# Five more places for the late weights, shorter laps of the last split weights, and the first turns by halves

### What is the reference?

```python
# first block, all 256 tokens, D = 1024, D_FF = 2816
for i in range(2):
    m = diff_attention(h, ...) if i == 0 else short_gated_conv(h, ...)
    h = layer_norm(ALPHA * h + m, ln1_g[i], ln1_b[i])
    h = layer_norm(ALPHA * h + swiglu(h, w_gate[i], w_up[i], w_down[i]), ln2_g[i], ln2_b[i])
# second block
h = h + parallel_mixer(rms_norm_2(h), w_in, ...)        # mLSTM heads and stick-breaking heads
h = h + memory_cross_attention(rms_norm_2(h), rms_norm_2(mem), wq, wkv, wo)
# peer_ffn: 8 heads, best 16 of 128 x 128 product keys, per token 128 experts
q = (x @ wq).reshape(T, 8, 2, 128)
s = einsum('thpc,hpnc->thpn', q, subkeys)
s_top, i_top = top_k(s, 16)                             # per half, then 16 of the 256 sums
ub, vb = u[experts], v[experts]                         # rows of 1024 floats
act = gelu(einsum('cd,ced->ce', x, ub)) * softmax(best)
y = einsum('ce,ced->cd', act, vb)
```

### What was edited?

Places. The kernel has three more slots: `LATE_K` and `LATE_V` on the memory of `fH` and `fL`, which are free after the last down projection, and `MIXED` on that of `xm`. To make room the small tiles of the mixer are laid out anew. `own`, `wout`, `xq`, `xo` and `pq` are spread over other places, and some are fetched before the last chunks of `STREAM`. Of those, chunks from the third chunk of `win` on alternate between two sets of `raw`, `wH`, `wL` instead of three, so that `raw2`, `wH2` and `wL2` come free for `wout` sooner; the last two are split in two parts. `wH`, `wL` and all tiles above stand 64 bytes higher.

Turns. The input of the first feed-forward layer is transposed contraction half by contraction half (`K_FIRST`), as it already was for the other layers. The first product takes the halves of x one after the other. The cross attention's first memory chunks change banks.

Search. The first search reads its scores from PSUM, the copy to SBUF waits for it, and the first gathers of `u` don't wait for the second head's scores any more.

```diff
@@ places
-LAST = [n % NR for n in range(NCH - NR, NCH)]
-SPLIT_PLACES = [BESIDE + i for i in LAST] + [BESIDE + NR + NS * m + i for i in LAST for m in range(2)]
-PLACE = [0, 1, 2, 3, 0, 1, 2, 3, 0, 1] + SPLIT_PLACES + [2, 3, 0, 1] + SPLIT_PLACES[:4]
-SLOTS = BESIDE + NR + 2 * NS
+LATE_K, LATE_V, MIXED = range(BESIDE + NR + 2 * NS, BESIDE + NR + 2 * NS + 3)
+PLACE = [LATE_V, LATE_K, 0, 1] + [2, 3] + [6, MIXED, 9, 12] + [0, 1, 2, 3] + [4, 5, 7, 10] + [8, 11, 9, 12] + [6, 0, 2, 3] + [1]
+SLOTS = MIXED + 1
-    return 2 if n < 2 or name in HALVES or (name in STEADY and i < 1) else 1
+    return 2 if n < 2 or n >= NCH - 2 or name in HALVES or (name in STEADY and i < 1) else 1
-K_FIRST = (T_CIN, T_GU1, T_WIN)
+K_FIRST = (T_GU0, T_CIN, T_GU1, T_WIN)
+def raw_of(n):
+    w = n - mixer(WIN[0])
+    return n % NR if w < 2 else w % 2
+def raw_lap(n):
+    before = [m for m in range(n) if raw_of(m) == raw_of(n)]
+    return len(before) + 1, before[-1] if before else None
     raw += [sb("raw2", [P, CW])]
+    at[0] += 64
     wH = [sb(f"wH{i}", [P, CW], F32R) for i in range(NS)]
@@ tensor, the first product
-        def first_block():
...
+        def first_piece(kq, t):
             wh, wl = wH[0], wL[0]
+            ts = slice(t * P, t * P + P)
+            e.wait_ge(s_hi, HI[0] + kq + 1)
+            e.wait_ge(s_th, 4 * T_X + 2 * t + 1)
+            for m, (l, w) in enumerate(((xH, wh), (xL, wh), (xH, wl))):
...
+            if j == 0:
+                idle(3)
+            first_piece(0, j)
+        first_piece(1, 0)
+        first_piece(1, 1).then_inc(s_used, 1)
@@ scalar, split
-                e.wait_ge(s_raw[n % NR], 16 * (n // NR + 1))
-                if n >= NS:
-                    e.wait_ge(s_used, n - NS + 1)
+                lap, last = raw_lap(n)
+                e.wait_ge(s_raw[raw_of(n)], 16 * lap)
+                if last is not None:
+                    e.wait_ge(s_used, last + 1)
@@ scalar, the key scores
             e.wait_ge(s_mixp, MIX_P[f"f scores {hd}"])
+            if hd == 0:
+                e.wait_ge(s_found, 1)
@@ vector, route_first
-            e.wait_ge(s_sc, 1)
-            t = [step(e.max(tv[:, i, 0:8], sc[:, i, :])) for i in range(2)]
+            e.wait_ge(s_mixp, MIX_P["f scores 0"])
+            found = [ps[6][:, i * P:i * P + P] for i in range(2)]
+            t = [step(e.max(tv[:, i, 0:8], found[i])) for i in range(2)]
@@ gpsimd, the gathers
-        e.wait_ge(s_mixp, MIX_P["f scores 1"])
...
+                if i == 1:
+                    e.wait_ge(s_mixp, MIX_P["f scores 1"])
@@ sync, the order of fetches
-            if early in (0, 2, 4):
-                fetch_own(early // 2)
+            if early in (0, 2, 4, 6, 8):
+                fetch_own((2, 3, 4, 0, 1)[early // 2])
...
-        fetch_own(3)
-        for n in range(first("win") + NR, first("win") + NR + 2):
-            fetch(n)
+        fetch_own(5)
+        fetch(first("win") + NR)
+        fetch_own(6)
+        fetch(first("win") + NR + 1)
...
-        for n in range(BESIDE, BESIDE + 2):
+        for n in range(7, 10):
             fetch_own(n)
-        for n in range(first("win") + NR + 3, NCH):
-            fetch(n)
+        fetch(NCH - 2)
+        for n in range(10, 12):
+            fetch_own(n)
+        fetch(NCH - 1)
-        for n in [*range(BESIDE + 2, late), own_first("sk"), *range(late, own_first("sk"))]:
+        for n in [*range(12, late), own_first("sk"), *range(late, own_first("sk"))]:
```

More of the change, by code:

```diff
@@ L285, in build @@
     o = [OW]
+    vs = sb("vs", [P, 2, 512], off=o)
+    vm = sb("vm", [P, 2, 512], off=o)
+    OS = o[0]
     ct = sb("ct", [P, 8, 5], off=o)
@@ L289, in build @@
     selt = sb("selt", [4, 4, OT], off=o)
-    gO = sb("gO", [4, 2, OT], off=o)
     qp = [sb(f"qp{i}", [P, 2, S + 3], off=o) for i in range(2)]
[L292 to L299, removed]
     XM = o[0]
     xm = sb("xm", [P, 2, D], off=o)
+    gi_i = sb("gi0", [4, S], off=o)
+    assert o[0] <= OW + 4 * FT * S
+    LATE = OW + 4 * FT * S
+    o = [LATE]
+    km = sb("km", [P, 4, S], off=o)
+    sT, mT = (sb(n, [P, P], off=o) for n in ("sT", "mT"))
+    Wt, Pm = (sb(n, [P, S], off=o) for n in ("Wt", "Pm"))
+    PT = sb("PT", [P, 2, P], off=o)
+    assert o[0] == LATE + 4 * CW
+    OM = o[0]
+    ks = sb("ks", [P, 4, S], off=o)
+    g_f, g1, g2, gB, gmm, gng = (sb(f"gi{i}", [4, S], off=o) for i in range(1, 7))
     assert o[0] <= OWNED
@@ L321, in build @@
     qrs = sb("qrs", [P, 3, 2], off=o)
[L322 to L326, removed]
     xr = sb("xr", [P, D // 2], off=[o[0]])
     zq = sb("zq", [P, 2, S], off=o)
-    sT, mT = (sb(n, [P, P], off=o) for n in ("sT", "mT"))
-    assert o[0] <= OWNED
+    gO = sb("gO", [4, 2, OT], off=o)
+    assert o[0] <= H0 + 4 * 2 * D
     o = [OM]
     xnQ, xqO, pr, aO = (sb(n, [P, QW], off=o) for n in ("xnQ", "xqO", "pr", "aO"))
+    o = [LATE]
     xT, xqT, pT, aT = (sb(n, [P, 2, P], off=o) for n in ("xT", "xqT", "pT", "aT"))
-    assert o[0] <= OK
-    o = [OK]
+    o = [OW]
     qs, sc = (sb(n, [P, 4, P], off=o) for n in ("qs", "sc"))
@@ L345, in build @@
     prod = [sb(f"prod{i}", [P, D], off=o) for i in range(2)]
-    wk = [sb(f"wk{i}", [P, TOPK * TOPK], off=o) for i in range(4)]
     o = [OS]
@@ L361, in build @@
     oQ = sb("oQ", [P, QW], off=o)
-    assert o[0] <= OWNED
+    wk = [sb(f"wk{i}", [P, TOPK * TOPK], off=o) for i in range(4)]
+    assert o[0] <= LATE
     slots = [sb(f"slot{i}", [P, CW], off=[BESIDE_AT[i]]) for i in range(BESIDE)]
@@ L367, in build @@
     slots += [sb(f"slot{BESIDE + i}", [P, CW], off=o) for i in range(2)]
-    o = [OX]
-    slots += [sb(f"slot{i}", [P, CW], off=o) for i in range(BESIDE + 2, SLOTS)]
+    slots += [sb(f"slot{BESIDE + 2}", [P, CW], off=[OX])]
+    o = [OX + 4 * CW + 64]
+    slots += [sb(f"slot{i}", [P, CW], off=o) for i in range(BESIDE + 3, LATE_K)]
+    slots += [sb(f"slot{i}", [P, CW], off=[x]) for i, x in ((LATE_K, LATE), (LATE_V, OW), (MIXED, XM))]
     o = [BASE]
@@ L372, in build @@
     o = [OX]
-    rows_ += [sb(f"rows{i}", [P, D], off=o) for i in range(4, 2 * NB)]
-    assert o[0] <= OX + (SLOTS - BESIDE - 2) * 4 * CW
-    ub, vb = rows_[:NB], rows_[NB:]
+    rows_ += [sb(f"rows{i}", [P, D], off=o) for i in range(4, 6)]
+    o = [OX + 4 * CW + 64]
+    rows_ += [sb(f"rows{i}", [P, D], off=o) for i in range(6, 2 * NB)]
+    assert o[0] <= OX + (LATE_K - BESIDE - 2) * 4 * CW + 64
+    ub, vb = rows_[NB - 1:-1], rows_[-1:] + rows_[:NB - 1]
     half = [slice(0, 512), slice(512, D)]
@@ L426, in build @@
     s_log, s_iob = (sem(n) for n in ("s_log", "s_iob"))
+    s_found = sem("s_found")
     def low(n):
@@ L445, in first_cols @@
         def first_cols(n, bank, H, L, use):
-            wh, wl = wH[n % NS], wL[n % NS]
+            wh, wl = wH[raw_of(n)], wL[raw_of(n)]
             o = ps[bank][:, 0:S]
@@ L489, in blocks @@
             for c in range(begin, 2):
-                wh, wl = wH[(n + c) % NS], wL[(n + c) % NS]
+                wh, wl = wH[raw_of(n + c)], wL[raw_of(n + c)]
                 for kk in range(4):
@@ L518, in last_piece @@
             def last_piece(i, t):
-                wh, wl = wH[(n + i) % NS], wL[(n + i) % NS]
+                wh, wl = wH[raw_of(n + i)], wL[raw_of(n + i)]
                 c, ts = order[i], slice(t * P, t * P + P)
@@ L538, in piece @@
             def piece(i, t, kk, begin):
-                c, wh, wl = order[i], wH[(n + i) % NS], wL[(n + i) % NS]
+                c, wh, wl = order[i], wH[raw_of(n + i)], wL[raw_of(n + i)]
                 ts = slice(t * P, t * P + P)
@@ L614, in idle @@
                 e.matmul(ps[3][:, :], junk[:, 0:P], junk[:, 0:512], start=True, stop=True)
-        def first_block():
+        def first_piece(kq, t):
             wh, wl = wH[0], wL[0]
[L619 to L638, removed]
+            ts = slice(t * P, t * P + P)
+            e.wait_ge(s_hi, HI[0] + kq + 1)
+            e.wait_ge(s_th, 4 * T_X + 2 * t + 1)
+            for m, (l, w) in enumerate(((xH, wh), (xL, wh), (xH, wl))):
+                if m == 1:
+                    e.wait_ge(s_tl, 4 * T_X + 2 * t + 1)
+                if m == 2:
+                    weights(0, kq)
+                for k in (2 * kq, 2 * kq + 1):
+                    r = e.matmul(ps[t][:, :], l[:, k, ts], w[:, k * 512:k * 512 + 512], start=m == 0 and k == 0, stop=False)
+            return r
         e.wait_ge(s_eps, 1)
@@ L644, in tensor @@
         for j in range(2):
+            e.wait_ge(s_x[j], 16)
             for q in range(2):
-                e.wait_ge(s_x[j], 16)
                 for i in range(4):
@@ L650, in tensor @@
                 r.then_inc(s_tp, 1)
-            idle(3)
-        first_block()
+            if j == 0:
[3 more added lines that the diff above has]
+        first_piece(1, 1).then_inc(s_used, 1)
         whole(blocks(0, 0, (None, None), T_X, 1))
@@ L737, in att_fill @@
             next(k1)
+            yield
             mem_turn(0)
-            yield
             whole(k1)
@@ L752, in att_fill @@
                 if i < 2:
```

(56 more changed lines are left out.)

### What does the profiler show before the change?

The page is one execution under the profiler, slowest core; times in us unless marked ns, Lnnn a source line. Parts: engine busy times, 40 slices in busy tenths (PEclk is TensorE's granted clock), DMA queues, the critical chain, the costliest instruction groups (busy, mean ns, idle before and its releaser), DMA issues.

```text
span 861.5 us, 13759 instructions; the slowest of 8 cores (851.8 to 861.5 us)
## 1 busy us (share of the span) xinstructions
PE 766.3 (89%) x5694; PEld 658.6 (76%) x5694; DVE 465.8 (54%) x716; ACT 374.7 (43%) x567; POOL 212.5 (25%) x268
## 2 busy tenths in 40 slices
PE   7999999999999999999999999999999999513334
PEld 4877787999999888999899999988898876200001
DVE  4546553855555545687575555554485812574332
ACT  4466878644444434534464444443373721000001
POOL 0098758400000004200140000000202420255552
PEclk8999999999999999999999999999999999855555
DMA  7957424775555554565557555568557989699996
GB/s 237 302 159 195 142 99 147 224 267 189 195 192 190 209 199 151 197 245 196 193 154 245 191 196 194 172 232 289 191 198 233 339 293 340 221 314 322 336 313 229
DMA packets 33055, 192.33 MB, mean 223 GB/s; under 512 B 3884, under 2 KB 4432, under 8 KB 14944
## 3 DMA queue, kind: packets, MB, share of 16 engines
q1 hardware_dynamic: 22032, 152.51, 52.0%
q0 software_dynamic: 10816, 38.87, 14.1%
q10 hardware_dynamic: 144, 0.07, 0.0%
HBM read 191.30 MB, written 0.13 MB: 222 GB/s over the span
## 4 chain that ended last, share of the span: by engine, by line
PE 71%; DMA 12%; DVE 8%; ACT 6%; issue 3%; POOL 1%; SPq 0%; DVEq 0%; POOLq 0%; ACTq 0%
PE banks L552 15%; PE banks L475 13%; PE banks L474 13%; PE banks L476 13%; PE banks L502 7%; DMA rows<-in_eu,row 5%; DMA rows<-in_ev,row 3%; DMA slot<-in_pq 2%; PE banks L533 2%; ACT wH L1092 2%; PE banks L863 1%; DMA h<-in_x 1%; PE banks L464 1%; ACT Sm L1214 1%; PE banks L455 1%
## 5 line engine op out<-in xcount | busy, mean ns | idle before, releaser
L2158 POOL TENSOR_TENSOR wL<-raw,wH 128x256 fp32r<-128x256 f32 x184 | 143.9, 820 | 536.2 <-ACT wH L1092 536.2
L1509 DVE TENSOR_TENSOR wL<-raw,wH 128x2048 fp32r<-128x2048 f32 (+1 forms) x92 | 205.9, 2244 | 128.5 <-ACT wH L1092 128.5
L1092 ACT ACTIVATE wH<-raw 128x2048 fp32r<-128x2048 f32 (+1 forms) x125 | 216.8, 1745 | 77.6 <-PE banks L552 62.8
L474 PE MATMUL banks<-xH,wH 128*128 128x256 f32 x872 | 242.4, 278 | 0.0
L475 PE MATMUL banks<-xL,wH 128*128 128x256 f32 x872 | 242.4, 278 | 0.0
L476 PE MATMUL banks<-xH,wL 128*128 128x256 f32 x872 | 242.4, 278 | 0.0
L474 PEld LDWEIGHTS banks<-xH,wH 128*128 128x128 f32 x872 | 165.2, 189 | 0.0
L475 PEld LDWEIGHTS banks<-xL,wH 128*128 128x128 f32 x872 | 163.7, 188 | 0.0
L476 PEld LDWEIGHTS banks<-xH,wL 128*128 128x128 f32 x872 | 163.7, 188 | 0.0
L1073 PE MATMUL banks<-rows,actm 128*32 128x256 f32 x256 | 34.6, 630 | 75.0 <-DMA rows<-in_ev,row 52.1
L1073 PEld LDWEIGHTS banks<-rows,actm 128*32 128x32 f32 x256 | 7.3, 140 | 101.8 <-issue 72.1
(11 more groups left out here) (423 smaller groups left out, 1189.5 us busy)
## 6 DMA issues: line engine op xcount, KB each, us to landing
raw<-in_gu SPq DMA_DIRECT2D x44, 1024.0 KB, 5.6
raw<-in_dn SPq DMA_DIRECT2D x22, 1024.0 KB, 5.7
raw<-in_cin SPq DMA_DIRECT2D x12, 1024.0 KB, 5.5
raw<-in_qkv SPq DMA_DIRECT2D x11, 1024.0 KB, 8.8
raw<-in_win SPq DMA_DIRECT2D x8, 1024.0 KB, 5.6
slot<-in_pq SPq DMA_DIRECT2D x8, 1024.0 KB, 16.6
gn<-in_gains POOLq DMA_DIRECT2D x10, 512.0 KB, 10.9
raw<-in_xk SPq DMA_DIRECT2D x4, 1024.0 KB, 6.2
```

Of the source, the lines that this page charges most:

```text
L474: e.matmul(o, wh[:, w0:w0 + P], H[:, k, :], start=k == 0, stop=False)
L1092: e.activation(wH[n % NS][:, c], raw[n % NR][:, c], ACT.Copy).then_inc(s_hi, 1)
L1509: e.tensor_tensor(wL[n % NS][:, c], raw[n % NR][:, c], wH[n % NS][:, c].bitcast(F32), ALU.subtract).then_inc(s_lov, 1)
L2158: r = e.tensor_tensor(wL[n % NS][:, d], raw[n % NR][:, d], wH[n % NS][:, d].bitcast(F32), ALU.subtract)
```

### How fast was the old version?

| what | before |
|---|---|
| time, median of 3 runs | 863.73 us (863.19 to 931.96) |
| the profiled execution, its own time | 862.76 us |
| its span, slowest core (core 2) | 861.5 us |
| spans of the eight cores | 851.8 to 861.5 us |
| TensorE busy | 766.3 us (89%) |
| VectorE, ScalarE, GpSimd busy | 465.8, 374.7, 212.5 us |
| read from HBM by the core | 191.30 MB |
| issue to landing of a `pq` chunk, median | 16.6 us |

### What was expected?

The prediction took the end to be a chain behind the transfers and the middle to be unchanged. Gains of 4.3 us at the tail and 1.5 us from the turns sum to 5.8: 863.7 to 857.9, said 858 us, between 850 and 864.

### Did it help?

The edit cost 1.2% of the run time.

The changed kernel takes 874.07 us (median of 20 runs), the kernel before 863.83 us: a ratio of 1.0115, with a 95% interval of 1.0106 to 1.0124. It is about 10 us slower, where 858 us had been forecast. The ratio leaves out the executions in which one die was held at a low clock.

What follows compares the result with a forecast made beforehand.

Steps and rivals of the forecast that it cites:

- the middle, where TensorE is never idle: Middle of the kernel: forecast to keep its time, with the 64 bytes expected to stay too; no gain or loss.
- The wait for pq: Kernel's end: TensorE's wait expected to go as wout, xq and pq start earlier, about 2.5 of 4.8 us idle.
- The search and the first gather: Tail: direct PSUM read takes the 0.39 us copy off the chain; first gather no longer waits for second head's scores, 1.4 us.
- The gathers move with their start: Kernel's end: 64 gathers of 0.5 MB take as long as their bytes need, so the end moves with the first gather.
- The turns by halves: At the start and in the first feed-forward layer: 1.5 us gained together, an estimate no row prices.
- The way to the other side: Late win chunks: split (8.56 us on GpSimd) no longer hidden, TensorE waits some 4 us on each of three; about 870 us.

### Why was the prediction wrong?

**The main cause: 64 bytes of address.** The change puts the split weights `wH` and `wL` (the stationary operand, loaded into the array) 64 bytes higher against `xH`, the tile that streams past them. Each product with 256 columns then starts 118.7 or 120.0 ns after the one before it, in place of 113.3, at a granted clock of 1.00. There are 2,616 of them. Weighted by the counts of blocks the mean goes from 113.5 to 118.9 ns, and 5.4 ns each are 14 us; the starts of the stages show 14.3 us lost before the mixer begins. With the 64 bytes alone in the old kernel, the slowest core of a die at full clock (0.93 granted on average) took 877.1 us against 865.4; with them taken out of the changed kernel it took 862.7. So 11.7 us are lost by the bytes and 2.7 won by all the rest, which makes 9.0 of the 10.2 us measured (the runs are of another chip). It is the place of the two operands against each other that counts: with the weights left where they were and `xH` put 64 bytes lower instead, the pitch was again 118.7 or 120.0 ns in every block counted.

**The step that failed** was the sentence that the middle, where TensorE is never idle, stays, and that the 64 bytes should stay without effect: a term put at nothing that measured 14 us. An engine that is busy all the time was read as an engine at its limit. It was never idle, but its rate changed: in the same 80 us of the first feed-forward layer on core 5, 100% busy at a granted clock of 1.00, it started 708 products before and 677 after.

**The wait for pq** (TensorE's wait for the weights of the expert queries) was to go, 2.5 us; this term missed too. From the first product of xo to the last key score the cores need 20.3 us in place of 21.7, 1.4 us less, and on the slowest core the wait even grew, from 2.5 to 4.2 us. The new places free wout, xq and xo: the first xo fetch is issued 17.5 us before the products of wout begin (702.4 us on core 2, wout 719.9), in place of 13.1 (694.9 and 708.0). But the first pq chunks were given the places on `wH1` and `wL1`, which the last chunk of `win` holds until its products are done, and the first pq fetch is issued at 718.8 us, 1.1 us before wout begins, where it was 0.7. The queue is in order, and its last 9 MB hardly start earlier.

**The search and the first gather** were put at 0.39 us for the copy of the scores that leaves the path and 1.4 us for the second head's scores that the gather no longer waits for. The first gather now comes 1.4 us before the last key score in place of 0.6 after it: 2.0 us, as forecast within 0.2.

**The gathers move with their start**, the forecast said: 101.2 us from the first to the last issued and 13.2 behind it, in both kernels. That reading held.

**The turns by halves** were put at 1.5 us, an estimate without a row. The first feed-forward layer starts 0.2 us sooner on average over the eight cores. On cores 4 to 7 alone it starts at 160.1 us in place of 160.8, and with the 64 bytes taken out at 159.6 (on another chip). The 64 bytes cost something here too: 288 products with 512 columns, for which `xH` is the stationary operand, start every 232 to 233 ns in place of 229, some 1 us by an estimate from these numbers. But the cores of one execution begin this layer up to 3.3 us apart, so no gain of the turns by themselves is shown.

**The way to the other side** that was named, a win chunk's split that no longer hides behind products when two sets of buffers take the place of three, didn't occur: from the first own weight to wout the cores need 49.0 us in place of 48.9. The time ended on the slower side for another reason, and the range of 850 to 864 us held none of it. A price for the move of a tile could not be read from the rows of before, but one sign of two rates stood in that trace: core 2 had 118 ns in its second feed-forward layer and 113 in its first, and seven cores had 113 in both. The forecast went by one core's busy shares, which read 100% at either rate.

At a granted clock of 1.00 the same instructions run at four pitches, which depend on how far apart their two operands start. The Trainium skill's page "SBUF — State Buffer", section "Who interferes with whom", gives TensorE two read ports, for the moving operand and for the weight load, and calls them independent; in section "SBUF: two separate sides" the same page of the Trainium skill says that TensorE never waits on anyone. The measurement speaks against full independence at this clock. At 0.81, where the pitch was 133 ns in every placement, it doesn't. What inside the memory or the array makes it so, no run here shows.

In the 80 us counted above, both of TensorE's rows, products and weight loads, are busy all the time. The Trainium skill's page "TensorE: Matmul & The Clock Gate", section "Back-to-back issue gap", says that the spacing in a stream of weight loads and products is set by both operations; the trace doesn't contradict it, but can't tell the two shares apart. For an isolated product the same section of the Trainium skill gives N / 2.4 + 2.5 ns, by which 256 columns would take 109.2 ns, an estimate from that formula; the shortest pitch measured here is 113.3.

### What carries over to other kernels?

When a tile's address moves, count products per microsecond in a long stretch that is 100% busy, in both traces, on several cores and at the same granted clock, before any wait is looked at; a busy share can't show a rate. Keep the distance between the stationary and the moving operand, modulo 256 bytes, when a layout is changed, or move both together, as the down projections here did by luck. For the rest of this change, a fetch is only as early as the last holder of its place allows, so the place of the first chunk that is waited for matters more than the number of places.

### What did the runs show of the hardware?

- The pitch of products with 256 columns, fp32r, each with its own weight load, was 113.3, 117.8, 118.7 or 120.0 ns at a granted clock of 1.00. It went by the start of the stationary tile less that of the moving one, modulo 256 bytes: at 64 only the first two occur, at 128 only the last two, at 192 nearly always 117.8 (703 of 751 blocks of 45), with one block at 118.7. Distance 0 was not tried for them.
- At a granted clock of 0.81 the placement made no difference: 602 such products in 80 us, 133 ns, at distances of 64, 128 and 192. On a die at that clock the old kernel took 950.5 us and 950.8 with its weights 64 bytes higher; on a die at full clock the same 64 bytes cost 11.7 us.
- Which of the two pitches of a placement a stage has is not fixed by the code. In the kernel before, 23 stages of 24 (three for each core) ran at 113.3 ns and one at 117.8 for its whole 120 us, and none changed on the way. In the changed kernel without the 64 bytes one core began its first feed-forward layer at 113.3 ns and went on at 117.8 after 15 us at a granted clock of 0.81. What decides it is open.
- Products with 512 columns went by it too, at a granted clock of 1.00. By the same distance they took 227 ns at 0 and 233 at 64 in the down projections, and 229 to 230 at 192, 232 to 233 at 128 and 233 at 64 in the first projections, where `xH` is the stationary one.
- On one chip, whose cores 4 to 7 were granted 0.87 with the kernel before, a kernel with the pitch of 118.7 ns was no slower than it (901.69 against 905.39 us) and was granted 0.89. On such a chip the rate must be read from the trace, not from the time. Why more was granted is open.
